# A two-layer encoder trunk with routed experts: the second mixture picks its first expert from tile 0's routing

### What is the reference?

```
g_w, g_idx = top_k(softmax(x @ w_group + b_group), 1)         # one of 4 groups
e_w, e_idx = top_k(softmax(e_logits of that group), 2)        # two of its 4 experts
w = g_w * e_w / sum(e_w)
out[token] = sum over its 2 experts of w * ((silu(x @ w1) * (x @ w3)) @ w2)
x = layernorm(ALPHA * x + out)
```

### What does the change do?

**Ranking by tile.** The ranking of logits becomes a function `rank(l, lo, hi)`. The first layer still ranks its three tiles in one go; in the second, tile 0 is ranked right after its logits and tile 1 right after its own.

**A first expert from tile 0.** PE sums tile 0's picks alone, by one product that is put between the last projection and tile 1's logits. DVE's `guess_first` waits for that sum, makes the sort key of tile 0, takes the largest, writes `biggest_i`, and builds `first_of`, which is 15 minus the expert's number plus 16384 for the expert chosen. In the final sort key `first_of` replaces the plain term, so that the expert already being loaded has the first turn whatever the full counts are. The former maximum and write of `biggest_i` go.

**First rows ahead of weights.** In the second layer too, DVE moves the first item's gathered rows right after the table is written, ahead of the weights and the late pick.

**Late pick turned last.** PE turns the late pick in `combine`, after the last item, and ACT moves it there, in both layers; its bank is now 4 in both.

**Idle products.** Before `tokens`, PE now does four idle products without waiting for anything, and one after it; before it was none and six.

```diff
-        LATE_BANK = (4, 7)
+        LATE_BANK = (4, 4)
...
-                if l == 0:
-                    turn_late_pick(l)
+                turn_late_pick(l)
                 tokens(1, 0)
...
+                if l == 1:
+                    keep_warm(2, 4)
                 pe.wait_ge(sem("tok_ready"), 6 if l == 0 else 10)
                 tokens(0, 0)
-                keep_warm(2, 6)
+                keep_warm(2, 6 if l == 0 else 1)
                 gather(l, 0, True, range(TILES[l]))
                 turn_gathered(l, 0, True)
                 tokens(0, 1)
-                if l == 1:
-                    turn_late_pick(l)
...
             project_rows(1, 1, range(6, HEADS))
+            pe.wait_ge(sem("picks_ready"), 2)
+            pe.matmul(ps[:, 6, 0:16], cst("ones"), Asum[:, 0:1, :], start=True, stop=True).then_inc(sem("totals_ready"), 1)
             logits_of(1, 0)
...
-                if l == 1:
-                    move_late_pick()
                 act.wait_ge(sem("weights_ready"), l + 1)
...
                     move(y_late[:, q * 256:(q + 1) * 256], ps[SLOTS * q:SLOTS * (q + 1), 1, 0:256]).then_inc(sem("y_late_ready"), 1)
-                if l == 0:
-                    move_late_pick()
+                move_late_pick()
...
+            def guess_first():
+
+                dve.wait_ge(sem("totals_ready"), 2)
+                step(dve.scalar_tensor_tensor(key, ps[:, 6, 0:16], float(EXPERTS), cst("last_minus_e"), ALU.mult, ALU.add))
+                step(dve.tensor_reduce(big, key, AX, ALU.max))
+                dve.tensor_copy(biggest_i[0:1, 0:1], big[0:1, 0:1]).then_inc(sem("biggest_ready"), 1)
+                step(dve.tensor_scalar(first_of, key, big, float(EXPERTS * 1024), ALU.is_equal, ALU.mult))
+                step(dve.tensor_tensor(first_of, first_of, cst("last_minus_e"), ALU.add))
...
-                made_key = begin(dve.scalar_tensor_tensor(key, counts, float(EXPERTS), cst("last_minus_e"), ALU.mult, ALU.add))
+                made_key = begin(dve.scalar_tensor_tensor(key, counts, float(EXPERTS), cst("last_minus_e") if fixed else first_of, ALU.mult, ALU.add))
...
                 if not fixed:
-                    step(dve.tensor_reduce(big, key, AX, ALU.max))
-                    dve.tensor_copy(biggest_i[0:1, 0:1], big[0:1, 0:1]).then_inc(sem("biggest_ready"), 1)
                     normalise(1, 1)
...
                 dve.tensor_copy(tab[0:1, l, ORDER:], table[0:1, ORDER:]).then_inc(sem("order_ready"), 1)
-                if l == 0:
-                    move_gathered(l, 0, True)
+                move_gathered(l, 0, True)
...
-                if l == 1:
-                    move_gathered(l, 0, True)
                 with dve.Fori(0, n) as g:
...
             row_logits(0)
+            rank(1, 0, 1)
+            guess_first()
             row_stats(1, 1)
             row_rroots(1)
             normalise(1, 0)
             row_logits(1)
+            rank(1, 1, 2)
             post_and_route(1)
```

More of the change, by code:

```diff
@@ L159, in trunk @@
         work = sb("work", [P, 7104])
[L160 removed]
+        small = sb("small", [P, 820])
         tab = sb("tab", [1, 2, LIVE_GROUPS + 1], I32)
@@ L1458, in last_dim, with rank, of_rank @@
                 return t.unsqueeze(2).broadcast_to([P, n, m])
+            ranked = []
+            def rank(l, lo, hi):
+                n = hi - lo
+                G = lg[:, lo:hi, 0:4]
+                quads = lg[:, lo:hi, :].rearrange("p n (a e) -> p (n a) e", e=4)
+                other, self_ = quads.unsqueeze(2).broadcast_to([P, 5 * n, 4, 4]), quads.unsqueeze(3).broadcast_to([P, 5 * n, 4, 4])
+                above_, same = prod4((PROD, TILE_PROD)[l], (5 * n, 4, 4)), prod4(PROD2, (5 * n, 4, 4))
+                begin(dve.tensor_tensor(above_, other, self_, ALU.is_gt))
+                after(begin(dve.tensor_tensor(same, other, self_, ALU.is_equal)))
+                earlier = cst("earlier").rearrange("p (i j) -> p i j", j=4).unsqueeze(1).broadcast_to([P, 5 * n, 4, 4])
+                made_same = begin(dve.tensor_tensor(same, same, earlier, ALU.mult))
+                made_gmax = begin(dve.tensor_reduce(gmax[:, lo:hi], G, AX, ALU.max))
+                after(made_same)
+                step(dve.tensor_tensor(same, same, above_, ALU.add))
+                step(dve.tensor_reduce(rank_[:, lo:hi, :].rearrange("p n (a e) -> p (n a) e", e=4), same, AX, ALU.add))
+                group_rank, valid = rank_[:, lo:hi, 0:4], cst("valid")[:, lo:hi] if l == 0 else cst("ones")[:, lo:hi]
+                step(dve.scalar_tensor_tensor(gone[:, lo:hi, :], group_rank, 0.0, last_dim(valid, n, 4), ALU.is_equal, ALU.mult))
+                def of_rank(dst, at, op):
+                    for i in range(lo, hi):
+                        ins = dve.scalar_tensor_tensor(dst[:, i, :].rearrange("p (g e) -> p g e", e=4),
+                                                       rank_[:, i, 4:20].rearrange("p (g e) -> p g e", e=4), at,
+                                                       gone[:, i, :].unsqueeze(2).broadcast_to([P, 4, 4]), op, ALU.mult)
+                        if i < hi - 1:
+                            begin(ins)
+                    return ins
+                of_rank(Asum, 2.0, ALU.is_lt).then_inc(sem("picks_ready"), 1)
+                begin(of_rank(AA[:, 0], 0.0, ALU.is_equal))
+                ranked.append((made_gmax, begin(of_rank(AA[:, 1], 1.0, ALU.is_equal))))
@@ L1470, in post_and_route @@
                     step(dve.tensor_copy(lg[:, 0:n, :], ps[:, 7, 64:64 + 20 * n].rearrange("p (n e) -> p n e", e=20)))
+                if l == 0:
+                    rank(l, 0, n)
+                made_gmax, made_AA = ranked[-1]
                 G = lg[:, 0:n, 0:4]
[L1472 to L1478, removed]
[L1479 to L1499 removed]
                 after(made_gmax)
```

24 lines of the change are left out of this document (6 added, 18 removed).

### What did one profiled run look like?

How to read it: one execution, slowest core, us unless ns; L and a number is a source line. 1 busy time by engine, 2 the same in 40 slices (tenths; PEclk the granted TensorE clock), 3 DMA queues, 4 the chain that set the end, 5 groups by cost and what they waited for, 6 DMA issues and landing times.

```text
span 758.3 us, 18765 instructions
## 1 busy us (share of the span) xinstructions
PE 688.0 (91%) x7547; PEld 420.8 (55%) x7548; DVE 302.8 (40%) x915; ACT 210.5 (28%) x546; POOL 18.2 (2%) x22
## 2 busy tenths in 40 slices
PE   6999789978999989988699999999987999999995
PEld 5887458744545455544237747856553555554551
DVE  0899751265222222221054402767147212222226
ACT  1641341252222212221032101477321222222211
POOL 0000000020000000000200000000000000000001
PEclk9999799989999999999699999999998999999998
DMA  9999331503699799999899800000107986925944
GB/s 290 360 390 378 103 140 61 217 0 117 243 383 394 276 389 375 343 365 360 318 345 387 325 0 0 2 1 2 56 0 277 399 345 221 405 107 198 406 167 164
DMA packets 87246, 176.42 MB, mean 233 GB/s; under 512 B 7824, under 2 KB 21881, under 8 KB 87209
## 3 DMA queue, kind: packets, MB, share of 16 engines
q1 hardware_dynamic: 73200, 158.41, 56.5%
q0 software_dynamic: 2528, 9.57, 3.5%
q10 hardware_dynamic: 11481, 7.94, 3.4%
HBM read 164.11 MB, written 11.80 MB: 232 GB/s over the span
## 4 chain that ended last, share of the span: by engine, by line
PE 65%; DMA 17%; DVE 7%; ACT 4%; issue 3%; ACTq 2%; POOL 1%; SPq 0%; DVEq 0%; POOLq 0%
PE ps L754 14%; DMA ring<-in_moe_w 14%; PE ps L775 8%; PE ps L544 7%; PE ps L668 4%; PE ps L908 4%; PE ps L884 4%; PE ps L975 3%; PE ps L726 2%; PE ps L640 2%; PE ps L651 2%; PE ps L737 2%; PE ps L822 2%; PE ps L943 1%; DVE work L1655 1%
## 5 line engine op out<-in xcount | busy, mean ns | idle before, releaser
L754 PE MATMUL ps<-ring,work 128*32 128x256 f32 x2816 | 165.1, 387 | 20.0 <-DMA ring<-in_moe_w 10.3
L754 PEld LDWEIGHTS ps<-ring,work 128*32 128x32 f32 x2816 | 96.4, 111 | 82.4 <-issue 32.8
L1066 ACT ACTIVATE work<-ps 128x256 f32<-128x256 f32 (+6 forms) x148 | 53.2, 373 | 234.2 <-PE ps L775 100.7
L1655 DVE TENSOR_TENSOR work<-work,ps 64x256 f32<-64x256 f32 x44 | 18.7, 425 | 202.8 <-ACT work L1186 183.3
L775 PE MATMUL ps<-ring,work 128*32 128x256 f32 x1408 | 90.0, 384 | 0.0
L726 PE MATMUL ps<-tok,work 128*32 128x256 f32 (+1 forms) x928 | 65.6, 390 | 0.0
L1403 DVE SCALAR_TENSOR_TENSOR work<-work,wdw 128x272 f32<-128x272 f32 x150 | 65.1, 493 | 1.0
L544 PE MATMUL ps<-xT,ring 128*128 128x272 f32 x256 | 59.3, 393 | 1.5 <-DMA ring<-in_conv_w_pw 1.4
L775 PEld LDWEIGHTS ps<-ring,work 128*32 128x32 f32 x1408 | 38.8, 109 | 35.9 <-DVE work L1657 13.1
L544 PEld LDWEIGHTS ps<-xT,ring 128*128 128x128 f32 x256 | 48.4, 190 | 11.8 <-issue 1.5
L1186 ACT ACTIVATE work<-ps 64x256 f32<-64x256 f32 x42 | 15.8, 375 | 88.9 <-PE ps L754 88.9
(11 more groups left out here) (267 smaller groups left out, 715.7 us busy)
## 6 DMA issues: line engine op xcount, KB each, us to landing
ring<-in_moe_w SPq DMA_DIRECT2D x120, 1024.0 KB, 12.1
ring<-in_conv_w_pw SPq DMA_DIRECT2D x12, 1024.0 KB, 11.9
ybuf<-work ACTq DMA_DIRECT2D x42, 128.0 KB
ybuf<-const POOLq DMA_DIRECT2D x2, 2560.0 KB, 11.2
ring<-in_kv_w_k SPq DMA_DIRECT2D x4, 1024.0 KB, 14.9
ring<-in_kv_w_v SPq DMA_DIRECT2D x4, 1024.0 KB, 11.2
ring<-in_attn_w_q SPq DMA_DIRECT2D x4, 1024.0 KB, 11.2
ring<-in_attn_w_o SPq DMA_DIRECT2D x4, 1024.0 KB, 10.8
```

The source lines that it names most:

```text
L754: last = pe.matmul(ps[SLOTS * q:SLOTS * (q + 1), 0, 0:256], xTg[:, k, :], w[:, k, (q % 2) * 256:(q % 2 + 1) * 256], start=(k == 0), stop=( ...
L1066: return act.activation(dst, src, ACT.Copy)
```

### What were the times without the change?

| | |
|---|---|
| median of three runs | 762.78 us |
| profiled execution: its own time | 760.1 us |
| its span, first to last instruction | 758.3 us |
| PE busy | 688.0 us (91%) |
| DVE busy | 302.8 us (40%) |
| ACT busy | 210.5 us (28%) |
| mean granted TensorE clock | 0.965 |
| HBM traffic | 232 GB/s over the span |

### What happened to the run time?

Run time went down by 0.57%.

Over 22 runs of each (those of the kernel before include the three of its first measurement) the changed kernel takes 758.45 us (median; 756.32 to 763.51) and the kernel before 763.62 us (759.2 to 768.04). The two medians are 5.2 us apart; the ratio of the runs is 0.9943, with a 95% interval from 0.9924 to 0.9962, which is 4.4 us faster, between 2.9 and 5.8. The forecast was 3.1 us. The profiled execution of the changed kernel has a span of 754.8 us, against 758.3 before (755.2 forecast), so 3.5 us of the gain are seen in the two traces.

The account below looks back on a forecast made before the run. The second mixture was taken to be as late as its first silu, held by DVE, TensorE and ACT in turn. Gains of 2.85 and 0.21 us off 762.78 gave 759.7 us, range 758.7 to 761.6.

Parts of the forecast that it names:

- Transfers: Second mixture's expert weights: issue 7.8 us earlier, at 564.5, but almost hidden already, so no gain to speak of.
- VectorE up to the table: Second layer's ranking on DVE: sum 0.4 later, smaller ranking and dropped maximum save more; table 0.5 us earlier (0.1 to 0.9).
- TensorE up to the gather: Idle passes begin at 570.8 without a wait, clock rises at 573.9, gather begins at 577.6, 2.9 us earlier.
- the rival that stands first in the prediction's list: Clock rises no earlier than before, at 575.9; gather at 578.6, silu at 587.2, 760.7 us; chance 0.20.
- ScalarE holds the silu: First silu waits for ACT's weight matrices and table load, beginning at 586.2, 2.85 us earlier than before.
- The rule on table loads: The skill's 1.38 us of draining per ACT table switch would give 761.1 us; the prediction took none of it.
- The tail costs nothing: After the last item, late rows start 0.6 us later, which fits into TensorE's 0.97 us wait for gathered rows.
- The size: Whole gain: 2.85 us at the first silu plus 0.21 from the longer first item, 3.06 us.
- The slow rival: Clock stays low through the first item, as earlier idle passes don't wake TensorE; silu 6.7 us later, 769 us; chance 0.05.

Follow-up runs that it names:

- the run with the early number alone: Changed kernel with idle products, late pick and first rows' move put back as in the kernel before; ratio 0.9975 to the kernel before.
- the late start: Changed kernel, but SP is told the first expert's number only where the kernel before told it, about 7 us later; ratio 0.9977 to the kernel before.
- matrices last: Changed kernel with the second mixture's four weight matrices built by ScalarE during the last item, not before the first silu; ratio 0.9907 to the kernel before.
- first rows late: Changed kernel with the first gathered rows moved behind weights and late pick again; ratio 0.9977 to the kernel before.
- the two cuts together: Changed kernel with weight matrices built during the last item and the last idle product before the gather removed; 757.06 us, ratio 0.9927 to the kernel before.
- the late pick ahead: Changed kernel with the second mixture's late pick turned and moved before the first item again; ratio 1.0020 to the kernel before.
- idle products all through: The two cuts together, plus one idle product before tile 1's logits and two before the counting products; ratio 0.9934 to the kernel before.

### Why was the prediction right, point by point?

- *Transfers.* Right in time (number 563.5 forecast, 563.34 to 563.48 measured; issue 564.5 and 564.53) and in worth: the run with the early number alone has its first silu 0.5 to 0.8 us earlier, and in that VectorE's shorter ranking is included. What the prediction left unsaid is that the rest of the change needs them; the late start showed 2.8 to 3.0 us.
- *VectorE up to the table.* Forecast 0.5 us earlier (0.1 to 0.9). Against the first trace of before it is 0.9: L1601 stood right behind the table's last write at 580.12; that write now begins at 579.16 and lasts 0.16, so with the same overlap the point is at 579.25. The guess did delay the statistics by 0.48 us (563.87 instead of 563.39), but DVE's ranking of tile 1 began only 0.09 later, at 567.36 instead of 567.27, since the last products of tile 1's logits still ran at full clock in this execution (1.07 us instead of 1.49). That is the moment of the clock's fall, and not the change: counted from tile 0's logits the table's last write is at 21.30 and 20.91 us in the two traces of before and at 20.32 in both of the changed kernel, and against the second of before, where these products ran at full clock too, VectorE's gain is 0.59. So the term was sized about right.
- *TensorE up to the gather.* 577.6 forecast, 577.41 measured, with the rise of the clock at 573.9 in both. Part of this is luck. The idle passes began at 570.34 and not at 570.8, and the clock rose 3.5 us after their beginning and not 3.1; the two errors cancel. And the delay is not constant, as the forecast took it to be: in the traces with matrices last, with first rows late and with the two cuts together the rise came 4.9 to 5.9 us after the first idle pass and the gather 19.2 to 20.0 us after the logits, instead of 18.6. That is the later clock of the rival that stands first in the prediction's list (its text calls it the second).
- *ScalarE holds the silu.* 586.2 forecast, 585.93 measured, directly behind the table load, and 0.53 us of it shown by moving the matrices.
- *The rule on table loads.* The silu began 0.02 us behind the load, and the load 0.01 us behind the last matrix; the 1.38 us of draining that the Trainium skill (ScalarE: Activation LUTs, "What ACT_TABLE_LOAD costs") adds to a switch appear here no more than in the earlier trace rows.
- *The tail costs nothing.* In the first trace it is so (19.77 us against 19.91, the cover down to 0.39 us). In two of the nine traces with the late pick turned last, the clock fell in the tail and cost 4.7 us, in none of the four with the old place. So few traces don't show that the change makes this more frequent, and the runs point the other way: 5 of the changed kernel's 22 runs lie more than 4 us above its fastest, and 13 of the 22 of the kernel before.
- *The size.* 3.06 us forecast; 3.49 in the first pair of traces, of which 3.12 at the first silu (2.85 forecast), 0.23 up to the last (0.21) and 0.14 behind it (nothing). The 0.27 at the first silu come from the gather, 0.19 earlier than forecast, for whose turned rows VectorE's move waited 0.20 us, and from 0.09 less between the move and the silu. Over the two traces of each kernel the first silu's gain, counted from tile 0's logits, is 2.8 to 3.2 us. The 4.4 us of the runs hold 3.06 and 3.49 in their interval, but the median of 758.45 us lies 0.25 us outside the forecast range, whose fast end was 758.7. The remaining 0.9 us were not traced to a cause. A likely one is that long executions became rarer: without those more than 4 us above the fastest, the medians are 761.26 and 757.88 us, 3.4 apart. The prediction had no term for this, and no long execution of the kernel before was profiled, so whether its tail is where the clock falls stays open.
- *The slow rival.* Its mechanism exists, but not where it was put: without any idle products the clock was up in time. A first product below full clock was seen in two traces (6.55 us with the late pick ahead, 4.53 with idle products all through), behind a wait of TensorE of more than 2 us. Such a wait is not enough: with the first rows late TensorE waited 2.74 us directly ahead of the first item, and the product took 3.66.

### What carries over to other kernels?

When several chains of almost equal length meet at one point, undoing one part of a change can cost most of the whole gain: in these traces the first silu fell back by 2.3 to 6.0 us for each of three parts (some of it by the clock's moments), and the last by 2.8 to 3.0 for the early transfers, where all together had gained about 3; doing one part alone brought 0.5 to 0.8. So cost a change by the next chain that stands behind the one removed, as the table load stood behind the gather here. And look at what stands in program order between two events that matter: a product, a copy or a table load that used to be hidden has its price as soon as its neighbour moves.

### What was not expected of the hardware?

The granted clock's fall moves between executions and can land in the tail: 4.7 us in 1 of 2 traces of the same kernel, behind a wait of 0.85 us, while waits of 0.97 and 1.05 us at the same place passed without a fall. And idle passes put into an earlier pause did not keep the clock up through the next wait of 2.35 us; it fell at the end of it, and the first product took 4.53 instead of 3.66 us. With the first rows late the clock outlasted a wait of 2.74 us.
